# Attention latents left unnormalized, their factors applied where keys and values are copied; the first two latent chunks computed together; token rows loaded later

**Profiler page.** How to read it: one execution, slowest core, us unless ns; L and a number is a source line. 1 busy time by engine, 2 the same in 40 slices (tenths; PEclk the granted TensorE clock), 3 DMA queues, 4 the chain that set the end, 5 groups by cost and what they waited for, 6 DMA issues and landing times.

```text
span 681.8 us, 9044 instructions; the slowest of 8 cores (671.7 to 681.8 us)
## 1 busy us (share of the span) xinstructions
PE 628.0 (92%) x3456; PEld 478.1 (70%) x3456; DVE 357.3 (52%) x626; ACT 313.4 (46%) x607; POOL 144.2 (21%) x142
## 2 busy tenths in 40 slices
PE   1999987999999797889989989898999999999997
PEld 1777987999999675668868867798995333354532
DVE  3527266677787625485494594546650051654021
ACT  4468286366786523463563453446651031334010
POOL 0322501000000253172270451123551020100000
PEclk9999999899999898899999999998999999999999
DMA  8997584566777221100201104697789998999996
GB/s 227 331 302 225 145 238 154 151 200 196 210 201 211 69 66 59 57 6 30 94 1 63 62 1 106 223 306 260 219 236 334 334 300 273 322 331 324 330 336 211
DMA packets 36811, 131.95 MB, mean 194 GB/s; under 512 B 4128, under 2 KB 4384, under 8 KB 36768
## 3 DMA queue, kind: packets, MB, share of 16 engines
q1 hardware_dynamic: 36768, 131.37, 61.9%
HBM read 130.83 MB, written 0.52 MB: 193 GB/s over the span
## 4 chain that ended last, share of the span: by engine, by line
PE 66%; DVE 13%; ACT 7%; DMA 6%; issue 4%; SPq 3%; POOL 1%; DVEq 0%; ACTq 0%
PE bank L1618 15%; PE bank L1959 11%; PE bank L1622 7%; PE bank L1639 5%; PE bank L1641 5%; PE bank L1640 5%; PE bank L1944 4%; DMA raw_a<-in_ckv 4%; DVE low_a L1039 3%; PE bank L1948 2%; DVE mx L1320 2%; PE bank L2005 2%; ACT high_a L639 1%; DMA raw_a<-in_wo 1%; ACT sq_raw L669 1%
## 5 line engine op out<-in xcount | busy, mean ns | idle before, releaser
L1039 DVE TENSOR_TENSOR low_a<-raw_a,high_a 128x1024 fp32r<-128x1024 f32 x104 | 133.1, 1299 | 76.0 <-ACT high_a L639 75.9
L639 ACT ACTIVATE high_a<-raw_a 128x1024 fp32r<-128x1024 f32 x110 | 113.7, 1053 | 54.1 <-DMA raw_a<-in_wo 24.4
L1618 PE MATMUL bank<-xq,high_a 128*128 128x384 f32 x320 | 98.2, 372 | 1.3 <-DVE low_a L1039 0.8
L1622 PE MATMUL bank<-xq,low_a 128*128 128x192 f32 x320 | 78.6, 256 | 0.0
L1618 PE MATMUL bank<-qn,high_a 128*128 128x384 f32 x256 | 75.8, 366 | 2.1 <-POOL low_a L576 2.1
L1622 PE MATMUL bank<-qn,low_a 128*128 128x192 f32 x256 | 62.8, 255 | 1.0 <-DVE qn L1039 1.0
L1618 PEld LDWEIGHTS bank<-xq,high_a 128*128 128x128 f32 x320 | 61.6, 193 | 2.0 <-DVE low_a L1039 1.0
L1622 PEld LDWEIGHTS bank<-xq,low_a 128*128 128x128 f32 x320 | 62.5, 196 | 0.0
L1639 PE MATMUL bank<-high_a,c_hi 128*128 128x512 f32 x128 | 52.2, 408 | 3.5 <-DVE kr_l L1039 2.2
L1640 PE MATMUL bank<-low_a,c_hi 128*128 128x512 f32 x128 | 51.4, 401 | 0.0
L1641 PE MATMUL bank<-high_a,c_lo 128*128 128x512 f32 x128 | 51.3, 401 | 0.0
(11 more groups left out here) (269 smaller groups left out, 1207.1 us busy)
## 6 DMA issues: line engine op xcount, KB each, us to landing
raw_c<-in_bin SPq DMA_DIRECT2D x34, 512.0 KB, 8.9
raw_a<-in_gate SPq DMA_DIRECT2D x32, 512.0 KB, 3.9
raw_a<-in_wo SPq DMA_DIRECT2D x32, 512.0 KB, 4.9
raw_b<-in_bin SPq DMA_DIRECT2D x30, 512.0 KB, 10.4
raw_c<-in_wob SPq DMA_DIRECT2D x20, 512.0 KB, 16.0
raw_a<-in_qup SPq DMA_DIRECT2D x12, 512.0 KB, 3.8
raw_b<-in_wob SPq DMA_DIRECT2D x12, 512.0 KB, 18.1
raw_a<-in_ckv SPq DMA_DIRECT2D x10, 512.0 KB, 11.3
```

The lines of the kernel that those rows point to most:

```text
L639: return nc.scalar.activation(dst, src, ACT.Copy)
L1039: return nc.vector.tensor_tensor(dst, src, high.bitcast(F32), ALU.subtract)
L1618: return nc.tensor.matmul(dst[:, 0:2 * WIN].rearrange("p (a w) -> p a w", a=2), w_hi[:, cols], both, start=first, stop=last)
L1622: return nc.tensor.matmul(dst[:, 0:WIN], w_lo[:, cols], highs, start=False, stop=False)
```

**Timings so far.**

| | before |
|---|---|
| median of 3 runs | 686.61 us |
| profiled execution, its span on the slowest core | 681.8 us |
| spans of the 8 cores | 671.7 to 681.8 us |
| TensorE matmul busy | 628.0 us (92%) |
| TensorE weight load busy | 478.1 us (70%) |
| VectorE busy | 357.3 us (52%) |
| ScalarE busy | 313.4 us (46%) |
| GpSimd busy | 144.2 us (21%) |
| moved by DMA | 131.95 MB, mean 194 GB/s |

**Reference program.**

```python
def mla_mixer(h, cos, sin, w_in, g_qa, w_q_up, g_kva, w_kv_up, g_qn, g_kn, w_o):   # h = rms_norm(x, a_norm)
    proj = h @ w_in                                   # (512 x 2048) @ (2048 x 3136)
    c_q, c_kv, k_rope, gate = jnp.split(proj, ...)    # 512, 512, 64, 2048 columns
    q  = (rms_norm(c_q, g_qa)   @ w_q_up ).reshape(B, S, 16, 192)
    kv = (rms_norm(c_kv, g_kva) @ w_kv_up).reshape(B, S, 16, 256)
    k_nope, v = jnp.split(kv, [128], axis=-1)
    k = concatenate([k_nope, broadcast(k_rope)])
    q, k = rms_norm(q, g_qn), rms_norm(k, g_kn)       # over 192 columns of each head
    # rotary on the last 64 columns of q and k
    o = dense_causal_attention(q, k, v).reshape(B, S, 2048)
    return (o * silu(gate)) @ w_o
# rms_norm(x, g) = x * rsqrt(mean(x*x) + EPS) * g,  EPS = 1e-6
# x = x + mla_mixer(...); then shared keys and values, and a sliding-window layer of the same width
```

**Modification.** Latents, their queries and the rotary key are split and used as they come from TensorE, with the gain alone. The key and value copies out of PSUM multiply by the latent's factor per token (there tokens are partitions), the rotary key gets its factor through a product `rkr` on GpSimd, and the query latents' factors only show in the EPS term of the head norm (`q_eps`). Three of four spreads over partitions go. The first two latent chunks advance together, two input blocks at a time, each in its own bank of four. Weights, inputs, token rows (`sq_raw`), the residual and the first tiles of the second layer are issued in another order.

```diff
-SQUARES = [("xs", i) for i in range(2 * TT)] + [("xw", i) for i in range(4)]
-SQUARES_AFTER = {3: 3, 5: 1, 6: 1, 7: 1, 8: 1, 9: 1, 10: 1, 11: 1, 12: 1, 13: 1}
+SQUARES = [("xw", i) for i in range(4)] + [("xs", i) for i in range(2 * TT)]
+SQUARES_AFTER = {7: 2, 9: 2, 11: 1, 13: 1, 16: 1, 18: 1, 25: 1, 26: 1, 29: 1, 31: 1}
+SQUARED_AT_LATENT = {1: 2, 2: 4, 3: 5}
+SQUARED_AT_GATE = {0: 8, 2: 10, 4: 12}
+XK_AFTER = {0: (0,), 1: (1, 2, 3), 2: (4,), 3: (5, 6, 7)}
+XQ_AFTER = {8: (0, 1), 9: (2, 3)}
+def latent_unit(j, half):
+    return 2 * half + j if j < 2 else 2 * j + half
...
             def residual(m):
-                sp.wait_ge(s_of, 4 * m + 4)
+                sp.wait_ge(s_used, used(unit("vup", 2 * GROUPS_A - 1)))
...
-                elif u == 0:
-                    sp.wait_ge(s_used, used(unit("vup", 2 * GROUPS_A - 1)))
+                elif u < 3:
+                    sp.wait_ge(s_of, (6, 11, 16)[u])
+                elif u == 3:
+                    sp.wait_ge(s_cql, KL)
...
# GpSimd, for each head group
+                nc.gpsimd.tensor_tensor(rkr[:, g % 2, :, :], rk[:, g % 2, :, :],
+                                        factor[:, F_K, :].unsqueeze(2).to_broadcast([P, TT, A_GRP]),
+                                        ALU.mult).then_inc(s_rkr, 1)
...
# ScalarE
-            for j in range(KL):
-                splits(end_ckv(j))
                 out_ready(N_CKV + j)
+                copy(c_hi[:, j, :], latent_bank(j)[:, :], gains[:, G_KVA + j:G_KVA + j + 1]).then_inc(s_ch, 1)
...
-                    copy(k_tok[:, t, :], key_bank(g, t)[:, :])
+                    copy(k_tok[:, t, :], key_bank(g, t)[:, :], factor[:, F_C, t:t + 1])
-                    square(k_sq[:, :], key_bank(g, t)[:, :]).then_inc(s_kc, 1)
+                    square(k_sq[:, :], key_bank(g, t)[:, :], factor[:, F_C, t:t + 1]).then_inc(s_kc, 1)
-                    copy(v_tok[:, t, :], value_bank(t)[:, :]).then_inc(s_va, 1)
+                    copy(v_tok[:, t, :], value_bank(t)[:, :], factor[:, F_C, t:t + 1]).then_inc(s_va, 1)
...
# VectorE
-            def queries_scaled():
-                dve.wait_ge(s_spread, F_Q + 1)
-                for k in range(KL):
-                    ins = nc.vector.scalar_tensor_tensor(
-                        out=cq_raw[:, k, :], in0=cq_raw[:, k, :], scalar=gains[:, G_QA + k:G_QA + k + 1],
-                        in1=bank[3][:, 0:WIN], op0=ALU.mult, op1=ALU.mult)
-                ins.then_inc(s_cqn, 1)
-            def latents_normalized(j):
-                if j == 0:
-                    dve.wait_ge(s_spread, F_C + 1)
-                nc.vector.scalar_tensor_tensor(out=ckv[:, j, :], in0=ckv[:, j, :],
-                                               scalar=gains[:, G_KVA + j:G_KVA + j + 1], in1=bank[2][:, :],
-                                               op0=ALU.mult, op1=ALU.mult).then_inc(s_cn, 1)
+            def latents_low(j):
+                dve.wait_ge(s_ch, j + 1)
                 dve.wait_ge(s_sqc, j + 1)
+                rest(c_lo[:, j, :], latent_bank(j)[:, :], c_hi[:, j, :],
+                     gains[:, G_KVA + j:G_KVA + j + 1]).then_inc(s_pd, 1)
...
# TensorE
-            for j in range(KL + 1):
-                n = N_CKV + j
-                bank_free(n)
-                for k in range(KD):
-                    ...
-            spread(F_K, bank[4], P, TT)
+            for n in range(XK_UNITS):
+                for j in range(2):
+                    if j == 0:
+                        pe.wait_ge(s_xl, n + 1)
+                    latent_rows(j, XK_CH * n, XK_CH * n + XK_CH)
+            latent_rows(2, 0, KD)
+            pe.wait_ge(s_cst, 16)
+            latent_sums(0)
+            latent_sums(1)
+            latent_rows(3, 0, KD)
+            latent_sums(2)
+            pe.wait_ge(s_sqc, 1)
+            pe.wait_ge(s_pd, 1)
+            latent_rows(KL, 0, KD)
+            latent_sums(3)
```

More of the change, by code:

```diff
@@ L210, in trunk @@
         qn, at_b, = place(at_x, ("qn", [P, A_HEADS, 2 * WIN], F32R))
-        c_hi, c_lo, qr, v_tok, prob_t, end = place(
-            at_b, ("c_hi", [P, KL, S], F32R), ("c_lo", [P, KL, S], F32R), ("qr", [P, A_HEADS, WIN], F32R),
+        gate, cq_raw, end = place(at_b, ("gate", [P, KD, WIN], F32), ("cq_raw", [P, KL, WIN], F32))
+        qr, v_tok, prob_t, end = place(
+            at_b + 16 * 1024, ("qr", [P, A_HEADS, WIN], F32R),
             ("v_tok", [P, S // P, A_GRP * VD], F32), ("prob_t", [P, 4 * WIN], F32))
@@ L221, in trunk @@
         xq_raw, _ = place(at_x1 + 4 * KD * WIN, ("xq_raw", [P, KD, WIN], F32))
-        kr_raw, kr0, krg, kr_t1, end = place(
-            at_v, *((n, [P, S], F32) for n in ("kr_raw", "kr0", "krg", "kr_t1")))
+        kr_t2, kr_sq, krg, kr_t1, end = place(
+            at_v, *((n, [P, S], F32) for n in ("kr_t2", "kr_sq", "krg", "kr_t1")))
         assert end <= at_x1
@@ L229, in trunk @@
         xkv, end = place(at_x1, ("xkv", [P, KD, WIN], F32))
[L231 to L234, removed]
+        c_hi, c_lo, at_th = place(at_t, ("c_hi", [P, KL, S], F32R), ("c_lo", [P, KL, S], F32R))
+        cq_sq, at_sq = place(at_th, ("cq_sq", [P, KL, WIN], F32))
         th, end = place(at_th, ("th", [P, KD // 2, WIN], F32))
@@ L238, in trunk @@
         (tmp, r_q, diag, cos_t, sin_t, at_cq) = place(
-            end + 12 * S, ("tmp", [P, 3, WIN], F32), ("r_q", [P, WIN], F32),
+            at_sq + 8 * UW, ("tmp", [P, 3, WIN], F32), ("r_q", [P, WIN], F32),
             ("diag", [P, TT, P], F32), ("cos_t", [P, TAB], F32),
@@ L484, in _ @@
                 sp.dma_start(raw(r, UW), io[name][i]).then_inc(ld[plan.slot[r]], 16)
[L485 to L488, removed]
+                for n in XK_AFTER.get(r, ()):
+                    sp.dma_start(xk_raw[:, XK_CH * n:XK_CH * n + XK_CH, :], io["xk"][n]).then_inc(ld_b[n], 16)
+                if (name, i) == ("ckv", 6):
                     sp.dma_start(cst[:, :], io["consts"]).then_inc(s_cst, 16)
                     sp.dma_start(pos_i[:, :], io["pos"]).then_inc(s_pos, 16)
+                if (name, i) == ("ckv", 7):
                     sp.dma_start(masks_f[:, :], io["masks"]).then_inc(s_masks, 16)
[L492 to L495, removed]
+                for n in XQ_AFTER.get(r, ()):
+                    sp.dma_start(xq_raw[:, XQ_CH * n:XQ_CH * n + XQ_CH, :], io["xq"][n]
+                                 ).then_inc(ld_b[XK_UNITS + n], 16)
                 for _ in range(SQUARES_AFTER.get(r, 0)):
                     load_squares()
+                if (name, i) == ("kup", 2):
+                    load_plain(3)
+                if (name, i) == ("vup", 2 * GROUPS_A - 1):
+                    load_plain(0)
+                if (name, i) == ("wo", 3):
+                    load_plain(1)
                 if (name, i) == ("wo", RING_A - 1):
-                    for m in range(3):
+                    for m in range(4):
                         residual(m)
-                    for u in range(4):
-                        load_plain(u)
                 if name == "wo" and RING_A <= i < 2 * RING_A:
@@ L695, in query_input_high, with latents_high @@
                 ins.then_inc(s_xh, 1)
-            for i in range(2):
-                splits(i + 1)
-                for n in range(XK_UNITS // 2 * i, XK_UNITS // 2 * (i + 1)):
+            for r, inputs in XK_AFTER.items():
+                splits(r + 1)
+                for n in inputs:
                     key_input_high(n)
-            for j in range(KL):
-                splits(end_ckv(j))
+            splits(latent_unit(2, 1) + 1)
+            def latents_high(j):
                 out_ready(N_CKV + j)
+                copy(c_hi[:, j, :], latent_bank(j)[:, :], gains[:, G_KVA + j:G_KVA + j + 1]).then_inc(s_ch, 1)
@@ L704, in _ @@
                 if j >= 2:
                     act.wait_ge(s_sum, j - 1)
-                square(sq_c[:, j % 2, :], bank[(N_CKV + j) % 2][:, :]).then_inc(s_sqc, 1)
-                input_squares((3, 5, 8, 8)[j])
+                square(sq_c[:, j % 2, :], latent_bank(j)[:, :]).then_inc(s_sqc, 1)
+            latents_high(0)
+            latents_high(1)
+            splits(latent_unit(3, 1) + 1)
+            act.wait_ge(s_cst, 16)
+            act.wait_ge(s_masks, 16)
+            copy(ident_bf[:, :], ident)
@@ L708, in _ @@
+            copy(mask_a[:, :, :], masks_f[:, 0:2 * S].rearrange("p (t s) -> p t s", t=2))
+            copy(mask_b[:, :], masks_f[:, 2 * S:2 * S + WIN])
+            for j in range(1, KL):
+                if j > 1:
+                    latents_high(j)
+                splits(end_ckv(j))
+                input_squares(SQUARED_AT_LATENT[j])
                 if j == 1:
-                    for n in range(XQ_UNITS):
+                    query_input_high(0)
+                if j == 2:
+                    for n in range(1, XQ_UNITS):
@@ L1095, in query_input_low @@
                 ins.then_inc(s_xl, 1)
-            for i in range(2):
-                splits(i + 1)
-                for n in range(XK_UNITS // 2 * i, XK_UNITS // 2 * (i + 1)):
```

(100 more changed lines are left out.)

169 lines of the change are left out of this document (71 added, 98 removed).

**Effect.** Run time went up by 2.3%.

The changed kernel took 700.87 us (median of 6 runs, 692.37 to 711.76) beside 687.25 us for the kernel before (6 runs, 683.53 to 691.76): 2.3% slower by the ratio of 1.0232 (95% interval 1.0162 to 1.0302), 2.0% by the medians. The forecast was 675 us. One thing has to be known for the numbers: the ratios leave out the runs in which cores of one die ran much later at a lower clock, which here leaves two of the changed kernel's six (700.51 and 700.96 us, with such cores on both dies), while the medians and the counts of runs are over all.

A forecast was written before the change was run, and what follows sets the result against it. TensorE was taken to bound the kernel nearly throughout. From 686.6 us, 13.5 us off the path and 1 us for earlier loads came off and 3 us for the head groups came on: 675.1 us, predicted as 675, range 667 to 683.

The forecast's parts named there:

- The start and the first latents: Up to 60 us: 3.5 us back from the wait for input blocks and 4 us from dips with lower clock behind them.
- 4.8 us lost to input blocks: From about 12.1 to 34 us: 81 matmuls issued where 104 could have been; the missing 23 are a wait for input blocks.
- two dips behind: Stretches like 56 to 60 us, 10 matmuls instead of 19 with VectorE and ScalarE full; two with lower clock behind give 4 us.
- The query latents and gates: Around 112 to 116 us: VectorE full, TensorE busy 1.76 us; with the diagonal's wait and other spreads' matmuls gone, 6 us back.
- the wait of 3.4 us for the diagonal: In the query latents and first gates, the spread there waits 3.4 us for its diagonal; counted within the 6 us there.
- The head groups: One more small GpSimd operation in the chain to the rotary key's low half, plus scaled copies: 3 us lost over four groups.
- Earlier loads for the last third: In the last third, where the DMA engines are busy, loads issued earlier may add a gain of 1 us.
- the gain should be carried to the end: Behind the 13.5 us taken off the path, everything follows from TensorE's position, so the gain should last to the kernel's end.
- The chance of 0.04 for slower: Whole kernel: chance 0.04 for slower, beside 0.76 for faster by over 1% and 0.20 for within 1%.
- the rival that was named: Start stays bound by landing bytes, about 5 us back; longer GpSimd chain and late squares take 8 us: 690 us.

**Why the prediction was wrong.**

The main cause of the slower time is TensorE's clock on a pair of cores. In the profiled run cores 4 and 5 were granted 0.81 of it for 158.8 us, from about 23 us on, and again for the last 50 us or so, and ended at 699 us, while four cores that kept the full clock ended at 664 to 671 us. All six runs of that measurement had such a pair, each with a mean clock of 0.94 or less; the metric is the slowest core.

The prediction in its steps, against the mean of the four cores (2, 3, 6 and 7) that kept the full clock in the profiled run, each taken before and after:

- The start and the first latents: 4.8 us lost to input blocks before 34 us, 3.5 of them to come back, and 4 more from two dips behind, 7.5 in all. Measured: the key latents took 60.6 us instead of 66.0, so 5.4, one half of it up to the end of the third chunk and one half behind. Right in kind, too large by 2.1. One reading behind it was wrong: the 4.8 us were not all a wait. On core 0 of the kernel before the first nine matmuls follow each other at 0.43 us, twice the usual spacing, which is 2 of the 4.8 us, and in the changed kernel the first 10 to 13 do so still.
- The query latents and gates: 6 us for the crowded VectorE and the wait of 3.4 us for the diagonal. Measured: 8.8 us, too small by 2.8. That wait is gone from the list of waits.
- The head groups: 3 us more, by a small GpSimd operation taken at half of 1.54 us. Measured: 3.1 us more, but not by that. The product took 0.22 us each time, and TensorE's wait for the rotary key's low half stayed at 8.8 us. On core 6, where the stage grew by 3.6 us, the waits for the scaled rotary key and for the values grew by 1.0 and 0.3 us, and TensorE's matmuls for the scores took 2.2 us longer: behind a wait that ended at 336 us it was granted 0.5 of the clock for 3.4 us, one more such stretch than before. Cores 2 and 7 have one more too, core 3 has not and grew by 2.1 us. The size was right by chance.
- Earlier loads for the last third, 1 us: nothing of it; the stretch from the output projection on took 251.2 us in both.
- The sum of these, 11.5 us off, is what the cores at full clock show, 11.4 us in the mean, partly by luck, as the two misses in the early stages cancel. On another chip of the same kind the changed kernel's one run with no lowered pair took 671.49 us, the kernel before's best runs 680.53 to 682.61 us.
- The step that failed is the one that said "the gain should be carried to the end": it took 0.21 us for a matmul on all eight cores, whatever they do. On a pair of cores the clock did not stay where the trace of before had it, which cost 31 us against the four cores. The chance of 0.04 for slower had no such term; and the rival that was named (a start bound by bytes, a longer GpSimd chain, 690 us) came nearer to the time with the wrong cause.

What in the change draws the fall is shown in part. Counted are runs in which a pair has a mean clock of 0.945 or less, where undisturbed cores have 0.98 to 0.99. On one other chip the kernel before had none in 13 runs (682.32 us); with only the first two chunks together and the token rows later it had 3 in 4 (704.74 us); the changed kernel had 6 in 10 (690.77 us), and without them it was 1% faster than the kernel before, ratio 0.9895 (0.9837 to 0.9954); and with the first two chunks one after the other again none in 4 (679.27 us). So on that chip the chunks together raise the odds. The 0 of 4 is thin by itself (with odds of 6 in 10 for a fall, 0.4 to the fourth power, one time in forty, would give it), and no trace there caught a long fall, so that it lay at the start, as on the first chip, is not shown. On a further chip the kernel with the chunks one after the other had 4 in 8 (689.88 us) and the kernel before 1 in 11 (687.47 us), and one trace there shows a fall that began at 573 us. So the chunks together are one way to a long fall and not the only one, and whether the rest of the change is another stays open. On another chip the level came in pieces of up to 15 us on all cores, and the changed kernel was faster, 681.70 against 691.71 us, ratio 0.9849 (0.9774 to 0.9924). The order of the two kernels thus depends on the chip, and the 2.3% belong to the first.

The fall costs less than its share of the clock: the two early stages took 21.9 us longer on core 4 than on the four cores at full clock, while 158.8 us at 0.81 take away 0.19 x 158.8 = 30.2 us of full clock. From 102 to 170 us core 4 issued 416 matmuls to core 6's 474, 12% fewer at a clock 19% lower, so a part of the matmuls' spacing there does not hang on the clock.

The Trainium skill, page "TensorE: Matmul & The Clock Gate", Part 1, tells of a peak-current limiter that takes a die to 13/16 of the clock within 5 to 20 us once three of its cores run dense matmuls, and holds it while the load lasts. The level agrees (0.81) and so does the delay: the first matmul of core 4 came at 11.9 us, the fall at about 23. The rest differs in this trace, and the measurement decides: cores 6 and 7 of the same die kept 1.00, the clock came back at about 182 us with TensorE as busy as before, and in the trace of the kernel before eight cores, the slowest of them with TensorE busy for 92%, did not fall at all. A whole die at the level was seen in single runs of other chips, as in the one of 770.33 us with TensorE's start held back, where all four cores of a die have 0.812 to 0.817. A rival with this level as its price and a chance of its own would have named what cost the time.

**What to carry to other kernels.**

When a change closes the last gaps of TensorE on all cores at once, the time of the slowest core also depends on whether the chip still grants the clock; forecast the cores' time and the chance of a lowered pair as two terms, and read the spans and clocks of all cores before any line of the slowest. This kernel is 11 us faster on undisturbed cores and was 14 us slower by the metric. Measure such a change on more than one chip, since the sign may turn with it.

**What the runs showed of the hardware.**

- The level 0.81, between the two levels of 1.2 and 2.4 GHz, comes in neighbouring pairs of cores (0 and 1, 2 and 3, 4 and 5, 6 and 7) together: 0.929 and 0.928 in the mean on cores 4 and 5, 0.990 and 0.985 on cores 6 and 7 beside them. In some runs both pairs of one die were low by about the same: 0.833 to 0.837 in one of the kernel before (750.61 us), 0.812 to 0.817 in one with TensorE's start held back (770.33 us), 0.913 to 0.919 in one with the first two chunks one after the other (708.14 us).
- Falls at the same stage start at nearly the same time, whichever pair it is. With the first two chunks together, the first one started at 20 to 24 us in every trace of two chips that has it. In the changed kernel, with the chunks together or one after the other, the falls over the last 50 us started at 624 to 626 us on two chips (at 646 us on the pair that an earlier fall had delayed).
- How long it is held differs by chip, as far as traces caught it: 158.8 us on the first, up to 15.2 us at a time on the second, 47 to 54 us up to the end of the kernel on the third (the first has these too), 111 us up to the end on the fourth.
- A fall over the last 50 us cost a pair some 10 us (674.3 and 677.4 us against 665.5), one over the last 111 us some 17 us (684.8 and 686.0 against 668 in the mean). On core 0 the DMA engines were at 0.98 for the first 67 us of that fall.
